# Compressed attention path in full 128-row tiles, shared keys copied by a DMA, one step to a pair of heads over ten pairs

**Trace summary.** How to read it: one execution, slowest core, us unless ns; L and a number is a source line. 1 busy time by engine, 2 the same in 40 slices (tenths; PEclk the granted TensorE clock), 3 DMA queues, 4 the chain that set the end, 5 groups by cost and what they waited for, 6 DMA issues and landing times.

```text
span 1851.0 us, 22866 instructions
## 1 busy us (share of the span) xinstructions
PE 1713.6 (93%) x9192; PEld 1191.3 (64%) x9192; DVE 957.7 (52%) x1806; ACT 631.0 (34%) x1119; POOL 54.5 (3%) x63
## 2 busy tenths in 40 slices
PE   7999877999998689989999999999999899989998
PEld 6665633444676334437646778888888784688886
DVE  5882400102444001026477586888766857685555
ACT  2142121112231111123267545222223525755443
POOL 2000000000000000000002000000000101200000
PEclk8999889999999899999999989999999898989999
DMA  9987799999947999993110113445544130034540
GB/s 383 403 324 324 290 396 421 421 421 421 412 172 322 411 409 421 417 422 154 69 46 1 39 53 137 159 184 201 206 182 182 49 134 24 27 123 171 182 160 23
DMA packets 62900, 430.05 MB, mean 232 GB/s; under 512 B 6592, under 2 KB 10816, under 8 KB 10944
## 3 DMA queue, kind: packets, MB, share of 16 engines
q1 hardware_dynamic: 62784, 428.48, 57.8%
HBM read 427.40 MB, written 1.05 MB: 231 GB/s over the span
## 4 chain that ended last, share of the span: by engine, by line
PE 70%; DMA 11%; DVE 11%; ACT 5%; issue 2%; SPq 1%; POOL 0%; DVEq 0%; ACTq 0%; POOLq 0%
PE bank L292 13%; PE bank L1148 12%; PE bank L296 9%; PE bank L298 9%; PE bank L297 9%; DMA ring<-in_ws_dram 8%; DMA work<-in_ws_dram 3%; PE bank L331 3%; PE bank L2192 3%; DVE ring_halves L2582 3%; ACT work_halves L2575 2%; PE bank L2233 2%; PE bank L2210 2%; DVE work L438 1%; PE bank L636 1%
## 5 line engine op out<-in xcount | busy, mean ns | idle before, releaser
L296 PE MATMUL bank<-work_halves 128*128 128x512 f32 (+1 forms) x1088 | 395.2, 363 | 11.8 <-DVE HH_halves L3228 5.5
L298 PE MATMUL bank<-work_halves,ring_halves 128*128 128x512 f32 (+1 forms) x1088 | 387.1, 356 | 0.0
L297 PE MATMUL bank<-HH_halves,work_halves 128*128 128x512 f32 (+1 forms) x832 | 287.8, 346 | 0.0
L1148 PE MATMUL bank<-ring,work 128*32 128x512 f32 (+2 forms) x848 | 259.5, 650 | 22.0 <-DMA work<-in_ws_dram 12.4
L1148 PE MATMUL bank<-work 128*32 128x512 f32 (+2 forms) x688 | 223.3, 642 | 32.2 <-DMA ring<-in_ws_dram 17.6
L296 PEld LDWEIGHTS bank<-work_halves 128*128 128x128 f32 x1088 | 208.3, 191 | 46.8 <-DVE HH_halves L3228 6.1
L298 PEld LDWEIGHTS bank<-work_halves,ring_halves 128*128 128x128 f32 x1088 | 208.1, 191 | 28.4
L2582 DVE TENSOR_TENSOR ring_halves<-ring,work_halves 128x2048 fp32r<-128x2048 f32 (+1 forms) x69 | 154.6, 2257 | 43.7 <-ACT work_halves L2575 43.7
L297 PEld LDWEIGHTS bank<-HH_halves,work_halves 128*128 128x128 f32 x832 | 160.4, 193 | 20.0 <-issue 1.7
L1431 DVE TENSOR_TENSOR work<-work,bank 128x512 f32<-128x512 f32 x14 | 9.6, 688 | 301.9 <-PE bank L1148 301.9
L1148 PEld LDWEIGHTS bank<-ring,work 128*32 128x32 f32 (+2 forms) x848 | 75.4, 139 | 106.5 <-issue 99.4
(11 more groups left out here) (382 smaller groups left out, 2528.7 us busy)
## 6 DMA issues: line engine op xcount, KB each, us to landing
ring<-in_ws_dram SPq DMA_DIRECT2D x280, 1024.0 KB, 10.0
work<-in_ws_dram SPq DMA_DIRECT2D x124, 1024.0 KB, 18.0
con<-in_con_dram SPq DMA_DIRECT2D x1, 1177.0 KB, 30.2
XX<-in_xT_dram SPq DMA_DIRECT2D x1, 1024.0 KB, 9.9
XX<-in_cT_dram SPq DMA_DIRECT2D x1, 1024.0 KB, 20.7
out_dram<-XX SPq DMA_DIRECT2D x1, 512.0 KB, 3.6
out_dram<-XX SPq DMA_DIRECT2D x2, 256.0 KB, 2.5
par<-in_par_dram SPq DMA_DIRECT2D x1, 338.0 KB, 2.8
```

Of the source, the lines that this page charges most:

```text
L296: pe.matmul(out, l[0], r[0], start=start, stop=False)
L297: pe.matmul(out, l[0], r[1], start=False, stop=False)
L298: return pe.matmul(out, l[1], r[0], start=False, stop=stop)
L1148: m = pe.matmul(b[c, :], left[:, k, c], ring_of(self.w[i])[:, 512 * k:512 * k + 512], start=first and k == 0, stop=last and k == 3, skip_g ...
```

**Old kernel.**

| profiled execution | value |
|---|---|
| its own time | 1852.77 us |
| its span | 1851.0 us |
| mean granted TensorE clock | 0.961 |
| TensorE matmul busy | 1713.6 us (93%) |
| DVE busy | 957.7 us (52%) |
| ScalarE busy | 631.0 us (34%) |
| GpSimd busy | 54.5 us (3%) |
| chain that ended last | PE 70%, DMA 11%, DVE 11%, ACT 5% |

**Task.**

```python
def mla_q(cq):
    q = _heads(_rms_norm(cq, mla_q_norm) @ w_uq, C_HEADS)      # 256 -> 8 heads x (64 + 32)
    return q[..., :C_NOPE_DIM], q[..., C_NOPE_DIM:]

def mla_kv(ckv):
    ckv = _rms_norm(ckv, mla_kv_norm)
    return _heads(ckv @ w_uk, C_HEADS), _heads(ckv @ w_uv, C_HEADS)   # 128 -> 8 x 64

q_c_rope = _apply_rope(q_c_rope, cos32, sin32)
k_c_rope = _apply_rope(c_kr[:, :, None, :], cos32, sin32)[:, :, 0, :]
k_c_nope_all = jnp.concatenate([k_c_nope_ctx, k_c_nope], axis=1)
k_c_rope_all = jnp.concatenate([c_krc, k_c_rope], axis=1)
y_c = _sweep_query_blocks(lambda qn, qr: _mla_core(qn, qr, k_c_nope_all, k_c_rope_all, v_c_all),
                          (q_c_nope, q_c_rope))
# first layer only: the context's own queries attend to the context, without rotation
```

**Modification.** The up-projection of queries makes full tiles of 128 rows: four with two heads' plain dimensions each, and two with four heads' rotated dimensions each (before: eight of 96 rows). Keys are projected two heads at a time (before: eight tiles of 64 rows). The rotated dimensions of four heads are rotated in one tile and then added into their places, and GpSimd copies the context's query rows that need no rotation. The shared key goes to the eight heads by a DMA instead of a copy on GpSimd. Eighteen steps between the pairs become ten, one to a pair over ten pairs. The bank lists for scores and values depend on the length of `share`, so they change over after ten pairs instead of eight.

```diff
-                for h, b in enumerate((0, 1, 6, 3, 7, 0)):
-                    ro.put(b, "uq", h)
+                for i, b in zip((4, 5, 0, 1, 2, 3), (0, 1, 6, 3, 7, 0)):
+                    ro.put(b, "uq", i)
...
-                rest = [("rot", 0), ("uq", 6), ("uq", 7), ("rot", 2), ("uk", 0), ("uk", 1), ("rot", 4), ("uk", 2), ("uk", 3), ("rot", 6)]
-                rest += [("uk", h) for h in range(4, 8)] + [("uv", i) for i in range(4)]
+                rest = [("rot", 0), ("uk", 0), ("rot", 1), ("uk", 1), ("uk", 2), ("uk", 3)] + [("uv", i) for i in range(4)]
...
-                    share = [3, 3, 2, 2, 2, 2, 2, 2]
+                    share = [1, 1, 1, 1, 1, 1, 1, 1, 1, 1]
...
-                    share = [3, 3, 3, 3, 3, 3, 0, 0]
+                    share = [1, 1, 1, 1, 1, 1, 1, 1, 1, 1]
...
-                pool.tensor_copy(self.rows32(self.kC), bc(self.rows32(self.kr), 8)).then_inc(st.pool("shared keys"), 1)
-                st.wait_ge(pool, "shared keys")
+                if not self.last:
+                    for i in range(2):
+                        st.wait_ge(pool, "evicted", ("uq", 4 + i))
+                        for j in range(4):
+                            t = pool.tensor_copy(self.qC[64:96, 4 * i + j, 256:512], self.qR[i][32 * j:32 * j + 32, 256:512])
+                        t.then_inc(st.pool("context queries", i), 1)
...
+            def sync_keys(self, sp):
+                self.st.wait_ge(sp, "rope", "kr")
+                self.st.wait_ge(sp, "proj", "vB")
+                sp.dma_start(self.rows32(self.kC), bc(self.rows32(self.kr), 8)).then_inc(s_keys[self.l], 16)
...
-                    mms(pe, b[0:96, 0:NQ], [(w[:, k, 96 * h:96 * h + 96], self.cq[:, k, 0:NQ]) for k in range(2)]).then_inc(st.pe("uq", h), 1)
+                    mms(pe, b[:, 0:NQ], [(w[:, k, P * i:P * i + P], self.cq[:, k, 0:NQ]) for k in range(2)]).then_inc(st.pe("uq", i), 1)
...
-                    mms(pe, b[0:64, :], [(ring_of(key)[:, 64 * h:64 * h + 64], self.ckv)]).then_inc(st.pe("uk", h), 1)
+                    mms(pe, b[:, :], [(ring_of(key)[:, P * i:P * i + P], self.ckv)]).then_inc(st.pe("uk", i), 1)
...
-                    mms(pe, b[rr, :].rearrange("p (h n) -> p h n", h=2), [(con_("rot32", rr, 0, 32), self.qC[rr, h:h + 2, 0:256])]).then_inc(st.pe("rot", h), 1)
+                    i = ev[1]
+                    b = bank_of(pe, st, self.ro, "rot", i)
+                    st.wait_ge(pe, "evicted", ("uq", 4 + i))
+                    mms(pe, b[:, 0:256], [(con_("rot32"), self.qR[i][:, 0:256])]).then_inc(st.pe("rot", i), 1)
...
+                    if h < 4:
+                        act.activation(self.qC[0:64, 2 * h, 0:NQ], b[0:64, 0:NQ], ACT.Copy, scale=96.0 ** -0.5)
+                        act.activation(self.qC[0:64, 2 * h + 1, 0:NQ], b[64:128, 0:NQ], ACT.Copy, scale=96.0 ** -0.5).then_inc(st.act("evicted", ("uq", h)), 1)
+                    else:
+                        act.activation(self.qR[h - 4][:, 0:NQ], b[:, 0:NQ], ACT.Copy, scale=96.0 ** -0.5).then_inc(st.act("evicted", ("uq", h)), 1)
...
-                    dve.tensor_tensor(self.qC[rr, h:h + 2, 0:256], a1, a2, ADD).then_inc(st.dve("qrope", h), 1)
+                    for i in range(4):
+                        rr = slice(32 * i, 32 * i + 32)
+                        dve.tensor_tensor(self.qC[64:96, 4 * h + i, 0:256], a1[rr, :], a2[rr, :], ADD).then_inc(st.dve("qrope", 4 * h + i), 1)
...
+                for m in (mix0, mix1):
+                    if freed[i] == (m.st, ("used", m.win[5])):
+                        m.sync_keys(sp)
                 sp.dma_start(ring_of(key), d["ws"][weights_of(sp, key)]).then_inc(slot_sem[slot_of[key]], 16)
```

More of the change, by code:

```diff
@@ L81, in constants @@
     r = np.zeros((P, P), np.float32)
-    for m in range(32):
-        if m < 16:
-            r[64 + m + 16, m] = -1.0
+    for m in range(P):
+        if m % 32 < 16:
+            r[m + 16, m] = -1.0
         else:
-            r[64 + m - 16, m] = 1.0
+            r[m - 16, m] = 1.0
     put("rot32", r)
@@ L103, in constants @@
     put("sin64", np.sin(a).astype(np.float32))
-    a = np.zeros((P, 256), np.float32)
-    a[64:96] = angles(32).T[np.arange(32) % 16]
+    a = angles(32).T[np.arange(P) % 16]
     put("cos32", np.cos(a).astype(np.float32))
@@ L228, in build @@
         s_out = ctx.enter_context(nc.semaphore("s_out"))
+        s_keys = [ctx.enter_context(nc.semaphore(f"s_keys{i}")) for i in range(2)]
         s_more = [ctx.enter_context(nc.semaphore(f"s_more{i}")) for i in range(4)]
@@ L1858, in __init__ @@
                 self.vC = wt(4, 512)
+                self.qR = [self.vC[:, i, :] for i in range(2)]
                 self.base = at[0]
@@ L1908, in __init__ @@
                 live_after = live
-                for h, b in enumerate((0, 1, 6, 3, 7, 0)):
-                    ro.put(b, "uq", h)
-                    self.events.append(("uq", h))
+                for i, b in zip((4, 5, 0, 1, 2, 3), (0, 1, 6, 3, 7, 0)):
+                    ro.put(b, "uq", i)
+                    self.events.append(("uq", i))
                 ro.i = 4
@@ L1919, in __init__ @@
                         self.scratch[ev[1]] = len(self.scratch)
-                self.rots = [[work[:, WORK - 2 * CW + 1024 * i + 512 * j:WORK - 2 * CW + 1024 * i + 512 * j + 512] for j in range(2)] for i in range(2)]
-                rest = [("rot", 0), ("uq", 6), ("uq", 7), ("rot", 2), ("uk", 0), ("uk", 1), ("rot", 4), ("uk", 2), ("uk", 3), ("rot", 6)]
-                rest += [("uk", h) for h in range(4, 8)] + [("uv", i) for i in range(4)]
+                self.rots = [[work[:, WORK - 2 * CW + 512 * i + 256 * j:WORK - 2 * CW + 512 * i + 256 * j + 256] for j in range(2)] for i in range(2)]
+                rest = [("rot", 0), ("uk", 0), ("rot", 1), ("uk", 1), ("uk", 2), ("uk", 3)] + [("uv", i) for i in range(4)]
                 if self.last:
                     pairs = [(0, 0), (0, 2), (0, 1), (0, 3), (1, 0), (1, 2), (1, 1), (1, 3)] + [(q, c) for q in range(2) for c in range(4, 8)]
-                    share = [3, 3, 2, 2, 2, 2, 2, 2]
+                    share = [1, 1, 1, 1, 1, 1, 1, 1, 1, 1]
                 else:
                     pairs = [(2, 0), (2, 2), (2, 1), (2, 3), (3, 0), (3, 2), (3, 1), (3, 3)]
-                    share = [3, 3, 3, 3, 3, 3, 0, 0]
+                    share = [1, 1, 1, 1, 1, 1, 1, 1, 1, 1]
                     for a in range(2):
@@ L2038, in pool @@
                         self.low_x(pool, st.pool, k, 1)
-                st.wait_ge(pool, "rope", "kr")
-                st.wait_ge(pool, "proj", "vB")
-                st.wait_ge(pool, "cos", "kB")
-                pool.tensor_copy(self.rows32(self.kC), bc(self.rows32(self.kr), 8)).then_inc(st.pool("shared keys"), 1)
-                st.wait_ge(pool, "shared keys")
+                if not self.last:
[4 more added lines that the diff above has]
+                        t.then_inc(st.pool("context queries", i), 1)
                 for i in range(8):
@@ L2095, in pe_part @@
                     rr = slice(64, 96)
-                    mms(pe, b[rr, 0:256], [(con_("rot32", rr, 0, 32), self.kr[rr, 0:256])]).then_inc(st.pe("rotated", name), 1)
+                    mms(pe, b[rr, 0:256], [(con_("rot32", rr, 64, 96), self.kr[rr, 0:256])]).then_inc(st.pe("rotated", name), 1)
                 elif name[0] == "v":
@@ L2147, in pe_late @@
                 if ev[0] == "uq":
-                    h, key = ev[1], ("uq", l)
+                    i, key = ev[1], ("uq", l)
                     w = k8(ring_of(key)[:, 0:1536], 768)
-                    b = bank_of(pe, st, self.ro, "uq", h)
+                    b = bank_of(pe, st, self.ro, "uq", i)
                     loaded(pe, key)
                     st.wait_ge(pe, "evicted", ("cq1", 0))
-                    mms(pe, b[0:96, 0:NQ], [(w[:, k, 96 * h:96 * h + 96], self.cq[:, k, 0:NQ]) for k in range(2)]).then_inc(st.pe("uq", h), 1)
-                    if h == 7:
-                        st.at["used", key] = st.at["uq", 7]
+                    mms(pe, b[:, 0:NQ], [(w[:, k, P * i:P * i + P], self.cq[:, k, 0:NQ]) for k in range(2)]).then_inc(st.pe("uq", i), 1)
+                    if i == 3:
+                        st.at["used", key] = st.at["uq", 3]
                 elif ev[0] == "uk":
-                    h, key = ev[1], ("ukv", l)
-                    b = bank_of(pe, st, self.ro, "uk", h)
+                    i, key = ev[1], ("ukv", l)
+                    b = bank_of(pe, st, self.ro, "uk", i)
                     loaded(pe, key)
                     st.wait_ge(pe, "evicted", ("ckv", 0))
-                    mms(pe, b[0:64, :], [(ring_of(key)[:, 64 * h:64 * h + 64], self.ckv)]).then_inc(st.pe("uk", h), 1)
+                    mms(pe, b[:, :], [(ring_of(key)[:, P * i:P * i + P], self.ckv)]).then_inc(st.pe("uk", i), 1)
                 elif ev[0] == "uv":
@@ L2188, in pe_scores @@
                     lq, lk = self.qC[0:96, h - 8, qs], self.kC[0:96, h - 8, ks]
```

(41 more changed lines are left out.)

**After the run.** Run time went down by 0.83%.

The kernel took 1836.58 us (median of 4 runs, 1835.99 to 1839.51), where 1841 had been forecast with a range of 1833 to 1852. Beside the kernel before, which the same comparison had at 1853.78 us, the ratio is 0.9917, 95% interval 0.9894 to 0.994. The profiled execution spans 1834.2 us, 16.8 us less than before.

What follows compares the result with a forecast made beforehand. TensorE was taken to set the pace in the second layer and to alternate with DVE in the first. Gains of 7 and 6 us, of 17 us of TensorE work, gave 1854.4 - 13 = 1841 us, range 1833 to 1852.

Steps and rivals of the forecast that it cites:

- its sign: Whole kernel: faster by over 0.5% at chance 0.67, within 0.5% at 0.25, slower at 0.08.
- The first layer's term: Second block's first layer, between pairs of heads: 9.5 us of TensorE work removed, 6 us of gain counted.
- The second layer's term: Second block's second layer, between pairs of heads: 7.7 us of TensorE work removed, 7 us of gain counted.
- TensorE sets the pace there: Second layer, 1545 to 1555 us: TensorE busy for all of it, DVE for 8.0 of 10.
- TensorE's wait for the rotation's product: Second layer, before the last query head's projection: the wait goes (0.70 us read on DVE), part of the gain at low clock.
- the DMA of the shared keys: GpSimd's copy of the keys becomes a DMA, needed only some twenty us after it can start; no gain counted.
- the low clock in thinned pairs: First layer's eight thinned pairs take 40 us instead of 35; with second layer's gain lost too, 1860 us; slower: 0.08.

**Why the prediction was right, and what it left out.**

**The main cause** is TensorE's work between the pairs of heads: full tiles of 128 rows need fewer columns streamed, 9.5 us less in the first layer and 7.7 us less in the second at 0.86 us for 512 columns. With as many columns put back into the changed kernel (products taken twice or more, or products that nothing reads), and nothing else altered, the time rose from 1836.58 to 1845.62 us: 9.0 of the 15.1 us between it and the kernel before (1851.69 us beside that run). The remaining 6 us go, by the traces, mostly with the start of the second layer: there TensorE waited 2.75 us in one piece and then had a granted clock of 0.57 for ten microseconds, and the changed kernel, with and without the work put back, keeps 1.00.

**The time and its sign were right.** Forecast was 1841 us, 13 less than the median before; measured was 1836.58, 15 to 17 less by the two medians of the kernel before (1851.69 and 1853.78). The range, 1833 to 1852, held it. That the sum came so close is in part luck, as the second layer shows.

**The first layer's term was right, its reason only in part.** Of 9.5 us of TensorE work 6 were to be gained, the rest lost to waits for DVE. From first to last score the layer fell from 108.8 to 102.4 us, 6.4 less; with the work put back it took 109.9. But TensorE's idle time in the layer is 3.6 us against 3.5 before (2.6 with the work put back), so against the old kernel waits took nothing. What is seen instead is the clock, 0.87 over the layer's first 13.5 us where it was 1.00: about 1.8 us, an estimate from these two numbers. The rest of the difference stays open.

**The second layer's term was mis-sized, and its reason was incomplete.** 7 us were forecast, nearly all of the 7.7 us of work removed; the layer fell by 10.5 us, from 76.2 to 65.7. Two errors partly cancelled. Columns brought less: with the work put back the layer took 69.8 us, 4.1 more. TensorE waits 2.7 us in the changed layer's first 20 us, 2.2 of them for DVE, against 0.5 with the work put back. The prediction's sentence that TensorE sets the pace there was read from a stretch with two steps to a pair, and no longer held once the steps were gone. DVE was also relieved of less than forecast: of four rotations two went, but each now ends in four additions of 0.42 us where one of 0.68 did, and the layer saves 3.0 us of DVE's 8.2. On the other side, the prediction saw that TensorE's wait for the rotation's product goes and that the clock behind it was low, but gave neither a price. They were the larger part: with the work put back the layer was still 6.4 us shorter than before, 4.1 us of it in TensorE's busy time, at a clock of 1.00 instead of 0.57 in the ten microseconds behind the wait, and 2.3 us in its waits.

**What was passed over: GpSimd's copy blocked DVE.** The prediction took the DMA of the shared keys as neutral, since the keys are needed only later. The DMA itself is: it was issued 43 us before the first score that reads the keys and took 4.8 us to land. But the copy (3.59 us) ran just when DVE added the two halves of a key rotation, both inputs in SBUF; that addition took 3.12 us instead of 0.43, in the second layer alone. In the first, the copy ran from 916.60 to 920.19 us while DVE waited for TensorE, and cost nothing. A product read from PSUM while the copy ran took its usual 0.42 us. The Trainium skill says so in "SBUF — State Buffer", section "Who interferes with whom": a DVE instruction with two SBUF inputs contends with a GpSimd instruction that reads SBUF, and one with at most one SBUF input, outside the modes that use two ports, does not; the trace agrees, by the 3.12 and 0.42 us. The kernel before with only the copy made a DMA took 1847.0 us, 4.7 less; its second layer fell by 4.1 us, 1.7 of them the wait itself (1.08 us instead of 2.75) and the rest with the granted clock, which was 0.83 instead of 0.57 in the ten microseconds behind the wait.

**The two parts don't add up.** The changed kernel with the copy put back on GpSimd took 1836.65 us, the same as with the DMA. The addition was blocked there too, for the same 3.12 us, but the second layer grew only 1.5 us (67.2 against 65.7): DVE's first maximum came 1.4 us later, and the clock stayed at 1.00. In the old order TensorE had run into a full wait of 2.75 us, for the bank that the rotation's product occupied; in the new order no projection waits for that bank, and scores and key steps fill the time. So the DMA is worth 4 to 5 us in the kernel before; in the one after it is worth at most these 1.5 us, and neither the median nor the traced span (1834.0 against 1834.2 us) shows them. The change is as fast without the DMA; either of two things, the DMA or the new order with its fewer columns, takes away most of that loss.

**The spread brought nothing.** The same ten steps set over eight pairs, two to the first and second pair, took 1836.28 us.

**The rival of the prediction, the low clock in thinned pairs, came only in small.** It put the first layer's eight thinned pairs at 40 us instead of 35. They took 26.9 us where they had taken 34.6, in part because two of the ten steps moved behind them. The clock falls once, to 0.87 in the stretch 921.90 to 935.44 us, where TensorE waits 2.4 us (0.1 us in as long a stretch before); from 935.44 to 948.89 it is 1.00. That thinning lowers the clock is not shown: with the work put back it was 0.88 over the layer's first 13.4 us.

**What stays open.** The kernel before with the DMA has a second layer of 72.1 us, and the changed kernel with the work put back one of 69.8. Of these 2.3 us about 1.7 go with the clock behind the wait (9.86 us at 0.83, an estimate) and 0.6 with TensorE's idle time (1.08 against 0.46 us). Which part of the change removes them no run moved alone: four rotations on DVE made two, the order of the projections, the banks, the split evictions. The parts by layer are read from one traced execution of each kernel, and the one with the work put back was 2.7 us above its median. The changed order's own small cost is seen in the trace but was not tried separately: the first score of each layer now waits for ScalarE's last eviction of a query tile, 0.42 us in the first layer and 0.21 in the second.

**What to carry to other kernels.**

Price each step of a matmul by its columns, then ask in the same stretch how long the slack of the next engine is: removed work pays one for one only until that engine sets the pace. Before costing a change, look for one operation whose longest duration is many times its median (here 3117 ns against 426), and see which engine ran beside it; in the second layer here it carried as much as the columns that the change is about, 4.1 us each. And a short wait of TensorE can be worth more than its length when the granted clock is low behind it (1.7 us less of waiting shortened the layer by 4.1), so two remedies for one wait must not be added up.

**What the runs showed of the hardware that was not expected.**

The waits ahead of a fall of the clock were short here. In the kernel before TensorE waited 2.75 us in one piece and was then granted 0.57 for 10 us, that is, mostly the lower of its two levels (1.2 of 2.4 GHz). In the kernel after, in the first layer, pauses of 0.41 and 1.23 us between short groups stood ahead of about four microseconds of slow matmuls; the timeline of TensorE (in brackets the idle time before a group and what ended it):

```profile
924.38 0.70 PE L2200 MATMUL bank<-work 64*128 64x256 f32 x2 [0.41 <-ACT work L2353]
925.01 1.12 PE L292 MATMUL bank<-work,ring 128*128 128x512 f32 x2
927.36 0.44 PE L2218 MATMUL bank<-con,work 128*128 128x128 f32 x2 [1.23 <-DVE work L2467]
...
928.39 1.56 PE L2200 MATMUL bank<-work 64*128 64x256 f32 x4
...
932.81 0.70 PE L2200 MATMUL bank<-work 64*128 64x256 f32 x4
```

Four score matmuls took 1.56 us at 928.39 and 0.70 us at 932.81. In the second layer of the same kernel the clock stayed at 1.00 behind a wait of 0.99 us ahead of the first transposes, and behind waits of 0.89 and 0.87 us with the copy put back on GpSimd. What tells these cases apart the runs don't show.

DVE's cost of an addition hardly falls with its partitions: 0.68 us for 32 partitions of 512 elements before, 0.42 us for 32 of 256 after, and 0.43 us for 128 of 256.
